# Filling products around TensorE's first modulation blocks, with the split of blocks and the order of loads changed

## The edit

Zeros are put into a new tile of 128x640. Products of this tile with itself, 512 columns wide, whose result nobody reads, are put on TensorE's list: ten ahead of the transposes of x, and two ahead of each half of each modulation block that TensorE computes. Block 7 moves from VectorE to TensorE. Block 2 moves ahead of the channel sums, and the blocks behind the norm's row transposes come in the order 4, 3, 7, 5, 6. The fourth load of modulation blocks goes ahead of the first two loads of projection weights.

```diff
-ADA_PE, ADA_DVE = (0, 1, 2, 4), (3, 5, 6, 7)
+ADA_PE, ADA_DVE = (0, 1, 2, 4, 7), (3, 5, 6)
...
+        fill = at("clock_fill", AR + 44, [P, P + HALF], F32R)
...
             for n in range(ADA_START // 2):
-                if n == 3:
-                    for u in range(2):
-                        load_unit(sp, u, 0, unit_src(w_in, 0, 8, in_cols(u), P))
                 sp.dma_start(ada_w0[:, n], unit_src(io["w_ada"][0], 0, 8, n * 512, 512)).then_inc(s_adaF[n], 16)
+            for u in range(2):
+                load_unit(sp, u, 0, unit_src(w_in, 0, 8, in_cols(u), P))
...
+            pool.memset(fill[:].bitcast(F32), 0.0).then_inc(s_ident, 1)
 
             pool.memset(pick[:], 0.0).then_inc(s_ident, 1)
-            pool.wait_ge(s_ident, 4)
+            pool.wait_ge(s_ident, 5)
...
         def setup_pe(pe):
-            pe.wait_ge(s_ident, 6)
+            pe.wait_ge(s_ident, 7)
...
+            pe.wait_ge(s_parC, 4)
+            fill_pe(pe, pM[:, 0, 0:HALF], 10)
             for j in range(KT):
                 if j % 4 == 0:
                     pe.wait_ge(s_xin[j // 4], 16)
...
             pe.wait_ge(s_cs, 1)
-            for b in (0, 1):
-                ada_direct_pe(pe, b)
+            for b in (0, 1, 2):
+                ada_direct_pe(pe, b, pM[:, 0, 0:HALF])
             pe.wait_ge(s_addV, KT - 1)
             sums_pe(pe, O[:, 0])
-            ada_direct_pe(pe, 2)
...
-        def ada_direct_pe(pe, b):
+        def fill_pe(pe, dst, n):
+
+            for _ in range(n):
+                pe.matmul(dst, fill[:, 0:P], fill[:, P:P + HALF], start=True, stop=True)
+
+        def ada_direct_pe(pe, b, dst):
 
             w = ada_src(pe, b)
             for m in range(2):
+                fill_pe(pe, dst, 2)
                 for k in range(KT):
                     last = pe.matmul(pM[:, 1, 512 + 2 * b + m:513 + 2 * b + m], w[:, k, m * P:(m + 1) * P], cs_c[:, k:k + 1],
                                      start=(k == 0), stop=(k == KT - 1), skip_group_check=True)
             last.then_inc(s_red, 1)
 
         def ada_first_pe(pe):
-            for b in range(3, ADA_START):
+            pe.wait_ge(s_xC, KT)
+            pe.wait_ge(s_fc, 4)
+            for b in (4, 3, 7, 5, 6):
                 if b in ADA_PE:
-                    ada_direct_pe(pe, b)
+                    ada_direct_pe(pe, b, pG[:, 1, HALF:])
                 else:
                     ada_pe(pe, b)
...
             for u in range(2):
                 split_lo(dve, u)
-            ada_dve(dve, ADA_DVE[3])
             dve.wait_ge(s_red, ADA_START)
```

## What the kernel has to compute

```python
cs = jax.nn.silu(c)
for i in range(DEPTH):
    mod = (cs @ w_ada[i] + b_ada[i])[:, None, :]
    shift1, scale1, gate1, shift2, scale2, gate2 = jnp.split(mod, 6, axis=-1)
    hm = rmsnorm(x, norm_g[i, 0]) * (1.0 + scale1) + shift1
    if i % 2 == 0:
        out = even_mixer(hm, ...)      # h @ w_in, SSD heads and pooling, @ w_out
    else:
        out = odd_mixer(hm, ...)       # differential attention
    x = x + gate1 * rmsnorm(out, norm_g[i, 1])
    hf = rmsnorm(x, norm_g[i, 2]) * (1.0 + scale2) + shift2
    x = x + gate2 * rmsnorm(conv_glu(hf, ...), norm_g[i, 3])
```

## Baseline

| | before |
|---|---|
| median of three runs | 2977.65 us |
| the profiled execution's own time | 2982.81 us |
| its span in the profile | 2980.8 us |
| PE busy | 2874.6 us (96%) |
| DVE busy | 1932.7 us (65%) |
| ACT busy | 1201.6 us (40%) |
| POOL busy | 455.9 us (15%) |
| granted TensorE clock, mean | 0.974 |
| chain that ended last, by engine | PE 89%, DVE 6%, ACT 2% |

### One profiled run, no edit

One profiled execution on the slowest core, in us unless ns is written; L12 is line 12 of the kernel. 1 busy time (PEld: TensorE's weight loads), 2 busy tenths in 40 slices (PEclk: granted clock), 3 DMA queues, 4 the chain that ended last, 5 costly groups with the idle time before them and its releaser, 6 DMA issues.

```text
span 2980.8 us, 34629 instructions
## 1 busy us (share of the span) xinstructions
PE 2874.6 (96%) x13471; PEld 2275.2 (76%) x13471; DVE 1932.7 (65%) x2480; ACT 1201.6 (40%) x1937; POOL 455.9 (15%) x327
## 2 busy tenths in 40 slices
PE   7899999999999999999998999999799999999999
PEld 6667776766868888888866888878676788887887
DVE  6777866655488666654467767766726966666253
ACT  3123335713244333343345565555624433334252
POOL 1420011063002222221000000000000122222010
PEclk7999999999999999999999999999899999999999
DMA  6455466113433222265340111111123222225453
GB/s 212 150 183 168 143 201 220 48 57 126 142 102 103 83 80 85 85 224 154 116 153 15 35 42 46 52 42 42 64 92 106 78 85 85 84 72 182 146 156 116
DMA packets 361672, 326.62 MB, mean 110 GB/s; under 512 B 11485, under 2 KB 319166, under 8 KB 361470
## 3 DMA queue, kind: packets, MB, share of 16 engines
q1 hardware_dynamic: 348470, 271.61, 29.2%
q0 software_dynamic: 12000, 48.61, 4.3%
q10 hardware_dynamic: 1040, 4.19, 0.4%
HBM read 263.88 MB, written 68.35 MB: 111 GB/s over the span
## 4 chain that ended last, share of the span: by engine, by line
PE 89%; DVE 6%; ACT 2%; issue 1%; DMA 1%; POOL 0%; SPq 0%; ACTq 0%; DVEq 0%; POOLq 0%
PE psum_gemm L1870 20%; PE psum_misc L1870 18%; PE psum_gemm L2302 8%; PE psum_gemm L216 6%; PE psum_gemm L217 6%; PE psum_gemm L220 6%; PE psum_misc L2366 3%; PE psum_gemm L2387 3%; PE psum_gemm L2375 2%; PE psum_gemm L318 2%; PE psum_misc L216 2%; PE psum_misc L217 2%; PE psum_misc L220 2%; DVE ada_w L496 1%; PE psum_misc L866 1%
## 5 line engine op out<-in xcount | busy, mean ns | idle before, releaser
L216 PE MATMUL psum_gemm<-h_hi,w_hi 128*128 128x512 f32 x816 | 333.6, 409 | 18.5 <-POOL h_lo L403 7.8
L217 PE MATMUL psum_gemm<-h_lo,w_hi 128*128 128x512 f32 x816 | 322.0, 395 | 0.0
L1795 DVE TENSOR_TENSOR ring_lo<-piece_raw,ring_hi 128x512 fp32r<-128x512 f32 x192 | 138.0, 724 | 240.4 <-ACT ring_hi L1789 239.8
L198 ACT ACTIVATE w_hi<-w_raw 128x1024 fp32r<-128x1024 f32 x93 | 97.8, 1055 | 471.6 <-PE psum_gemm L220 339.3
L220 PE MATMUL psum_gemm<-h_hi,w_lo 128*128 128x512 f32 x816 | 254.4, 393 | 0.0
L203 DVE TENSOR_TENSOR w_lo<-w_raw,w_hi 128x1024 fp32r<-128x1024 f32 x93 | 122.5, 1321 | 142.6 <-ACT w_hi L198 142.6
L1789 ACT ACTIVATE ring_hi<-piece_raw 128x512 fp32r<-128x512 f32 x192 | 112.6, 592 | 241.7 <-PE psum_misc L1870 201.4
L216 PEld LDWEIGHTS psum_gemm<-h_hi,w_hi 128*128 128x128 f32 x816 | 155.2, 190 | 71.9 <-issue 32.6
L1870 PE MATMUL psum_misc<-h_hi,ring_hi 128*128 128x512 f32 x512 | 199.7, 390 | 0.2 <-DVE ring_lo L1795 0.2
L1870 PE MATMUL psum_misc<-h_hi,ring_lo 128*128 128x512 f32 x512 | 199.2, 389 | 0.0
L1870 PE MATMUL psum_misc<-h_lo,ring_hi 128*128 128x512 f32 x512 | 199.2, 389 | 0.0
(11 more groups left out here) (408 smaller groups left out, 6853.7 us busy)
## 6 DMA issues: line engine op xcount, KB each, us to landing
ada_w<-in_w_ada SPq DMA_DIRECT2D x40, 1024.0 KB, 5.3
w_raw<-in_f_w_up SPq DMA_DIRECT2D x52, 512.0 KB, 4.5
ffn_act_scratch<-gate_act SPq DMA_DIRECT2D x42, 512.0 KB, 2.6
piece_raw<-in_f_w_down SPq DMA_DIRECT2D x80, 256.0 KB, 2.9
piece_raw<-ffn_act_scratch SPq DMA_DIRECT2D x80, 256.0 KB, 2.9
pair_raw<-in_f_w_up SPq DMA_DIRECT2D x36, 512.0 KB, 4.9
w_raw<-in_e_w_in SPq DMA_DIRECT2D x29, 512.0 KB, 6.5
x_scratch<-x_res SPq DMA_DIRECT2D x3, 4096.0 KB, 12.5
```

Of the source, the lines that this page charges most:

```text
L198: act.activation(w_hi[:, s], w_raw[:, s], ACT.Copy).then_inc(s_hi, 1)
L216: pe.matmul(o, wh, rh[:, k, c], start=(k == 0), stop=False)
L217: pe.matmul(o, wh, rl[:, k, c], start=False, stop=False)
L1795: dve.tensor_tensor(Al[:, idx % 7, 0:n], src, Ah[:, idx % 7, 0:n].bitcast(F32), ALU.subtract).then_inc(s_wl, 1)
```

## Measured

Run time went up by 0.75%.

The changed kernel took 3001.15 us (median of four runs, 2991.52 to 3003.62), the kernel before 2979.1 us on the same chip (four runs, 2977.39 to 2981.0). The ratio is 1.0075, with a 95% interval of 1.0057 to 1.0093: 17 to 28 us slower. The prediction had 2974 us with a range of 2970 to 2994 us.

A forecast was written before the change was run, and what follows sets the result against it. TensorE was taken to bound the kernel until the first norm is scaled. Block start 31.4 us plus blocks and sums at full clock put the modulation near 57.8 us, 3.7 us earlier, giving 2974 us, range 2970 to 2994.

The forecast's parts named there:

- that the clock would hold: TensorE's modulation blocks: the fills may take away the lower clock; three blocks at about 3.3 + 0.9 us end at 44.
- The likeliest case: Modulation ahead of the first norm: full clock holds, modulation ready near 57.8 us, 3.7 us earlier; 2974 us in all.
- The rival case: TensorE's blocks: fills too thin, four blocks at 7.0 + 1.7 us, modulation near 79 us, about 2995 us; slower had 0.29.
- The ten front fills: TensorE ahead of the transposes: ten products at 0.23 us delay everything behind by 2.3 us; blocks start at 31.4 us.
- it was not on the path while VectorE computed it: At the modulation's addition, VectorE waited 2.56 us for TensorE, so VectorE's block 7 is not on the path by itself.
- The predicted sum: TensorE up to the modulation: starts, blocks, channel sums and small sums at full clock, blocks 4 and 7 together 8.4 us.
- VectorE's square sums hold nothing up: VectorE ahead of the channel sums: square sums end at 41.5 us, before TensorE's three blocks end at 44.
- a shift of the modulation reaches the first projection in full: Behind the modulation: norm and first projection follow at their old pace, so the gain, 3.7 us, reaches the end.

## Looking back

### Why the prediction was wrong

**The main cause.** The change put more work on TensorE in a stretch where TensorE decides when the first norm can be scaled, and did not raise its clock there. The modulation came 17.7 us later (79.24 against 61.55 us). Runs split this: with no filling products at all it came at 68.56 us (7.0 us for block 7 on TensorE and the new order); with the ten front fills alone at 70.64 us (2.1 us more); with two fills per half block as well, the change as made, at 79.24 us (8.6 us more). The two fills per half block are the largest part, and they brought nothing that these traces show: the granted clock fell to 0.50 (1.2 GHz) at 36.0 us with them and at 37.6 us with the front fills alone. The twenty fills took 9.1 us. Each of these times is from one profiled execution, and the first block alone started anywhere between 31.8 and 32.8 us in the four kernels with front fills, so the parts hold to about a microsecond.

**The step that failed: that the clock would hold.** The likeliest case was a full clock through the blocks, with a filled block at 4.2 us and the modulation near 57.8 us (its own terms add up to 57.4 us). A filled block took 8.54 us, as the grant was 0.50 from 36.0 us on. The rival case, fills too thin to hold the clock and a modulation near 79 us, was the true one, at 79.24 us; the outcomes slower by over 0.2% had been given a chance of 0.29. Nothing in the profile of before showed how much filling holds the grant beside narrow products, so the better choice was not supported. The range, too, was drawn short: it ended at 2994 us while the rival stood at 2995 us. The measured 3001.15 us lies 6 us above the rival's total as well.

**Two were too thin, and eight did not pay.** With eight fills of zeros per half block the grant stayed at 1.00 from before the blocks to 55 us. A block then took 7.27 us, against 6.83 us with no fills at the lower clock. The first three blocks together took 21.8 us in this way (32.75 to 54.55 us), against 15.8 us in the kernel with the front fills alone (32.67 to 48.48 us), which had the full clock for its first 5 us without paying for it. Even with eight the grant fell at 55 us, in the channel sums, and again at 68.7 us. Holding the clock in this way costs more than it gives back, and that kernel took 2992.15 us against 2976.4 us for the one before. What lies between two and eight fills was not run.

**The ten front fills.** The prediction priced them at 0.23 us each, 2.3 us. They took 4.23 us (18.36 to 22.59), 0.42 us each, while the first 16 records of transposes behind them took 1.91 us; without fills the first 24 took 4.69 us. The fills did not bring the full clock earlier. In the kernel with no fills the transposes were 0.21 us apart until 22.2 us and 0.11 us behind it; with the fills the spacing of products halved at 22.4 us. The fills stood in the slow stretch and the transposes ran behind it, which gave back part of their time: the first block started 2.7 us later (31.81 against 29.10 us), and 3.6 us later in the kernel with the front fills alone. The term was nearly right in size by luck, as two errors offset: the price of a fill was too low, and what the transposes gain behind them was left out.

**Block 7.** That it was not on the path while VectorE computed it was right: VectorE waited 2.56 us for TensorE at the addition in the kernel before. Moved alone to TensorE, it made the modulation 6.15 us later and VectorE idle for 12.49 us ahead of the addition. The predicted sum counted it at the price of the full clock.

**The order.** The prediction said that VectorE's square sums hold nothing up, and did not ask whom the channel sums hold up. VectorE's list has the reciprocal ahead of its blocks 5, 6 and 7. With block 2 ahead of the channel sums the reciprocal came at 50.55 us instead of 43.18 us, VectorE idled 7.57 us for it, and with this order alone the modulation came at 65.81 us, 4.3 us late, now set by VectorE. This and block 7 do not add: together they cost 7.0 us and not 10.4, since with block 7 moved away VectorE is free early again and waits 8.02 us for TensorE at the addition. In the changed kernel that wait was 11.43 us, so there TensorE alone set the time. Whether the new order of the loads has a part in the 4.3 us was not run.

**What followed.** That a shift of the modulation reaches the first projection in full was right: both moved by 17.7 us. The measured difference of the medians is 22 us, with 17 to 28 us in its interval, so a shift of 17.7 us lies within it. In the six other kernels that were run, with the modulation 4.3 to 16.9 us later than before, the median was later by the same amount within 4 us. Whether a few us beyond the shift are a lasting effect was not settled.

### What to carry to other kernels

A filling product is work on the engine's own list: where that engine ends last, it must shorten the products beside it by more than its own length, and the clock must be seen to hold in the windows before its price at full clock is used. Narrow products at half the clock (6.83 us a block) were cheaper than the same products with enough filling to keep it (7.27 us). A price at full clock needs a row that shows the full clock over the whole stretch: the first microseconds of the narrow products had it in every kernel here, and the rest did not. And when a product is moved ahead of a short step whose result another engine waits for, look at all that stands behind that wait in the other engine's list.

### What the runs showed of the hardware

The granted clock that the windows give is not to be trusted in the first 22 us here. In the window 15 to 18 us of the changed kernel it reads 1.00:

```profile
15.00:18.00 3.00, 3.00 (x5) 0.27 (x2) 1.36 (x2) 0.00 (x0) 0.00 (x0) 1.00 1.05 386
```

and it reads 1.00 in every window from there to 35 us, yet the ten wide products that start at 18.36 us are 0.42 us apart, where the same products at a recorded 1.00 in the run with eight fills were 0.24 us apart (1.93 us for eight, from 32.75 to 34.68 us). In the kernel without fills the transposes tell the same: 0.21 us apart until 22.2 us, 0.11 us from there. TensorE began at the lower level, and the windows do not show the rise. The Trainium skill, "TensorE: Matmul & The Clock Gate", section "Wait — 56ns, not 53.3ns?", gives 426.7 ns between products of 512 columns on a cold array and 215.7 ns on a warm one. The spacing of 0.42 us agrees with the first of these; the 0.24 us of the eight lies somewhat above the second.

Products of zeros can keep the clock up: with eight per half block the grant was 1.00 until 55 us, where with two it was 0.50 from 36.0 us on. Narrow products alone do not, though TensorE shows as busy all the time. How long the full clock lasts behind the start of the first block differs between kernels by about 2 us in ways these runs do not explain: 2.9 to 5.0 us in the five kernels without fills in their blocks (3.7 us in the kernel before), 4.2 and 4.5 us in the two kernels with two fills per half block. So no delay of the fall by two fills is seen, and one of a microsecond would not be seen in one trace of each.
